# A decoder kernel of Strassen-Winograd products: causal products moved behind the fourth block product, the sixth product summed afresh, gate products moved from GpSimd to VectorE

### What is the reference?

```python
z = gelu(h @ w_in)                      # 1024 x 4096
u, v = split(z, 2)
v = layer_norm(v) * ln_g                # over 2048 features
ws = tril(w_s)                          # 8 groups of 128 x 128
sv = einsum('gts,bnsge->bntge', ws, v) + b_s
y = (u * sv) @ w_out
```

### What does the change do?

Three edits, all for n = 2 and 3.

1. `mini(n, "c11")` moves from ahead of position 3 to behind the second unit of position 4. Position 5 now begins a fresh sum, because the causal product takes the banks that held position 3. `snap(n, 2)`, which saves position 3, moves ahead of the first split of position 5. DVE gets one new operation of 128 x 2048, `block_of["c12"] += block_of["c22"]`, which puts position 3 back into c12; `add_block` of c22 and c12 waits for it.
2. The order of `normalise` on ACT is now c11, c12, c22, c21: c11 and c22 stand at later places, c12 at an earlier one, c21 where it was.
3. The gate products leave POOL for DVE's queue. A block's gate is now eight operations of DVE in a row. The gate of c11 stands behind `split_low(n, 5, 1)`, that of c22 behind `next_low(n, 1)`, that of c12 behind `next_low(n, 2)` instead of behind `next_low(n, 3)`, and that of c21 stays whole behind the second split of position 1.

```diff
-                    start, stop = k == 0 and pos in CHAIN_START, k == 3
+                    starts = pos in CHAIN_START or (pos == 5 and kind(n) == "u")
+                    start, stop = k == 0 and starts, k == 3
...
-                    if pos == 3 and kind(n) == "u":
...
-                        mini(n, "c11")
...
+                        if pos == 4 and k == 1 and kind(n) == "u":
...
+                            mini(n, "c11")
...
                 split_high(n, 4, 2)
+                if kind(n) == "u":
+                    normalise(n, "c11")
                 split_high(n, 4, 3)
 
+                if kind(n) == "u":
+                    snap(n, 2)
                 split_high(n, 5, 0)
...
+                if blk in ("c12", "c22") and kind(n) == "u":
+                    dve.wait_ge(p5_added, n - 1)
...
+            def gate(n, blk):
+
+                gate_sum(n, blk, 0)
+                gate_sum(n, blk, 1)
+                gate_product(n, blk, 0)
+                gate_sum(n, blk, 2)
+                gate_product(n, blk, 1)
+                gate_sum(n, blk, 3)
+                gate_product(n, blk, 2)
+                gate_product(n, blk, 3)
...
                 split_low(n, 5, 1)
+                if kind(n) == "u":
+                    gate(n, "c11")
                 sum_t(n, 3)
                 split_low(n, 5, 2)
...
+                    nc.vector.tensor_tensor(block_of["c12"], block_of["c12"], block_of["c22"], ALU.add)\
+                      .then_inc(p5_added, 1)
                 split_low(n, 5, 3)
```

More of the change, by code:

```diff
@@ L93, in block_piece, with norm_count @@
     return 16 * n + 4 * BLOCKS.index(blk) + m + 1
+def norm_count(n, blk, m):
+    return 16 * (n - 2) + 4 * ["c11", "c12", "c22", "c21"].index(blk) + m + 1
 def s_sum(n, i):
@@ L278, in trunk @@
         relued = sem("relued")
+        p5_added = sem("p5_added")
         acted = sem("acted")
@@ L1021, in single @@
                     high_combo(n, "s4")
+                if kind(n) == "u":
+                    normalise(n, "c12")
                 split_high(n, 5, 3)
@@ L1031, in single @@
                 split_high(n, 6, 2)
+                if kind(n) == "u":
+                    normalise(n, "c22")
                 split_high(n, 6, 3)
@@ L1271, in count_v, with gate_sum @@
                       .then_inc(ln_counted, 1)
-            def gate(n, blk, m):
+            def gate_sum(n, blk, m):
                 fb = int(blk[2]) - 1
@@ L1421, in single @@
                     low_combo(n, "s4")
+                if kind(n) == "u":
+                    for kept in (2, 3):
+                        for bank in set_of(slot(n, kept)):
+                            emptied(dve, ("product", n, kept), bank)
+                    nc.vector.tensor_tensor(block_of["c12"], block_of["c12"], block_of["c22"], ALU.add)\
+                      .then_inc(p5_added, 1)
                 split_low(n, 5, 3)
@@ L1437, in single @@
                 if kind(n) == "u":
-                    gate(n, "c22", 0)
-                    gate(n, "c22", 1)
+                    gate(n, "c22")
                 next_low(n, 2)
                 if kind(n) == "u":
-                    gate(n, "c22", 2)
-                    gate(n, "c22", 3)
+                    gate(n, "c12")
                 next_low(n, 3)
@@ L1456, in double @@
                     split_pair_low(d, 0, 5)
-                    for m in range(4):
-                        gate(3, "c21", m)
+                    gate(3, "c21")
                     split_pair_low(d, 0, 6)
@@ L1572, in _ @@
                                     pattern=[[0, GROUPS], [-1, P]], channel_multiplier=1).then_inc(ws_masked, 1)
[L1573 to L1578, removed]
-                            emptied(pool, ("product", n, 6), bank)
-                        else:
-                            pool.wait_ge(acted, acted_count(n, blk, m))
-                        emptied(pool, ("mini", n, blk), bank)
-                        nc.gpsimd.tensor_tensor(block_of[blk][:, m, :], scratch[:, j % 2, :], block_of[blk][:, m, :],
-                                                ALU.mult).then_inc(gated, 1)
 _INS = ["x", "norm1_g", "norm2_g", "mlp_w1", "mlp_w2", "final_g", "a_w_in", "a_ln_g", "a_ws", "a_bs", "a_w_out"]
```

42 lines of the change are left out of this document (18 added, 24 removed).

### Where does the old version spend its time?

How to read it: one execution, slowest core, us unless ns; L and a number is a source line. 1 busy time by engine, 2 the same in 40 slices (tenths; PEclk the granted TensorE clock), 3 DMA queues, 4 the chain that set the end, 5 groups by cost and what they waited for, 6 DMA issues and landing times.

```text
span 1181.0 us, 13087 instructions
## 1 busy us (share of the span) xinstructions
PE 1131.8 (96%) x5129; PEld 939.1 (80%) x5129; DVE 751.6 (64%) x798; ACT 561.5 (48%) x861; POOL 46.4 (4%) x39
## 2 busy tenths in 40 slices
PE   7989999899899979999999999999999999999995
PEld 6768888788778768888878888888878888888884
DVE  4876555545645867664874746547478666677656
ACT  7645344453344324455656544564553333333443
POOL 0000000105013200000000000000000000000000
PEclk8999999999899989999999999999999999999998
DMA  8045053342485595314053653544889165233213
GB/s 321 1 143 178 25 193 140 143 143 107 164 303 210 174 389 202 143 72 138 6 179 107 213 179 138 179 147 166 294 302 351 64 238 223 92 134 132 107 36 142
DMA packets 75949, 195.37 MB, mean 165 GB/s; under 512 B 3152, under 2 KB 4208, under 8 KB 68976
## 3 DMA queue, kind: packets, MB, share of 16 engines
q1 hardware_dynamic: 75824, 194.52, 45.5%
q10 hardware_dynamic: 64, 0.02, 0.0%
HBM read 133.71 MB, written 60.82 MB: 165 GB/s over the span
## 4 chain that ended last, share of the span: by engine, by line
PE 82%; DVE 7%; ACT 4%; DMA 3%; issue 2%; POOL 1%; SPq 0%; DVEq 0%; ACTq 0%; POOLq 0%
PE banks L374 27%; PE banks L378 26%; PE banks L379 26%; PE banks L429 1%; DVE left_and_right L1177 1%; DVE rows L1311 1%; PE banks L447 1%; POOL rows L1583 1%; DVE ring_low L1141 1%; DVE s_low L1207 1%; ACT ring_high L807 1%; DMA spare<-v_blocks 1%; DMA sums<-rows 1%; DMA left_and_right<-sums 1%; DVE spare L1311 1%
## 5 line engine op out<-in xcount | busy, mean ns | idle before, releaser
L832 ACT ACTIVATE pair_high<-left_and_right 128x1024 fp32r<-128x1024 f32 x168 | 176.8, 1060 | 277.7 <-PE banks L374 190.2
L1141 DVE TENSOR_TENSOR ring_low<-left_and_right,ring_high 128x512 fp32r<-128x512 f32 x224 | 153.5, 691 | 240.6 <-ACT ring_high L807 240.1
L1149 DVE TENSOR_TENSOR pair_low<-left_and_right,pair_high 128x1024 fp32r<-128x1024 f32 x168 | 205.1, 1232 | 142.7 <-ACT pair_high L832 142.4
L807 ACT ACTIVATE ring_high<-left_and_right 128x512 fp32r<-128x512 f32 x224 | 139.5, 630 | 293.5 <-PE banks L374 190.3
L374 PE MATMUL banks<-pair_high 128*128 128x512 f32 x672 | 263.5, 392 | 9.0 <-DVE pair_low L1149 8.1
L378 PE MATMUL banks<-pair_low,pair_high 128*128 128x512 f32 x672 | 262.6, 391 | 0.0
L379 PE MATMUL banks<-pair_high,pair_low 128*128 128x512 f32 x672 | 262.5, 391 | 0.0
L374 PE MATMUL banks<-s_high,ring_high 128*128 128x512 f32 x384 | 150.6, 392 | 8.3 <-DVE scratch L1283 5.4
L374 PEld LDWEIGHTS banks<-pair_high 128*128 128x128 f32 x672 | 126.8, 189 | 37.2 <-DVE pair_low L1149 9.1
L379 PE MATMUL banks<-s_high,ring_low 128*128 128x512 f32 x384 | 150.2, 391 | 0.0
L378 PE MATMUL banks<-s_low,ring_high 128*128 128x512 f32 x384 | 150.2, 391 | 0.0
(11 more groups left out here) (91 smaller groups left out, 1214.0 us busy)
## 6 DMA issues: line engine op xcount, KB each, us to landing
left_and_right<-sums SPq DMA_DIRECT2D x42, 1024.0 KB, 7.4
sums<-rows SPq DMA_DIRECT2D x36, 1024.0 KB, 5.3
left_and_right<-in_mlp_w_dram SPq DMA_DIRECT2D x36, 1024.0 KB, 6.1
left_and_right<-in_a_w_in_dram SPq DMA_DIRECT2D x20, 1024.0 KB, 5.3
v_blocks<-rows SPq DMA_DIRECT2D x8, 1024.0 KB, 4.4
left_and_right<-in_a_w_out_dram SPq DMA_DIRECT2D x8, 1024.0 KB, 7.3
spare<-v_blocks SPq DMA_DIRECT2D x6, 1024.0 KB, 7.2
sums<-spare SPq DMA_DIRECT2D x6, 1024.0 KB, 4.3
```

The lines of the kernel that those rows point to most:

```text
L807: nc.scalar.activation(ring_high[k][:, :], right_place(n, pos)[:, k, :], ACT.Copy)\
L832: nc.scalar.activation(pair_high[(k + 2) % 4][:, :, :], pair_of(d, pos, k), ACT.Copy)\
L1141: nc.vector.tensor_tensor(ring_low[k][:, :], right_place(n, pos)[:, k, :], ring_high[k][:, :].bitcast(F32), ALU.subtract).then_inc(low_don ...
L1149: nc.vector.tensor_tensor(pair_low[e][:, :, :], pair_of(d, pos, k), pair_high[e][:, :, :].bitcast(F32), ALU.subtract).then_inc(low_done, 1)
```

### How long did it take before?

| | before |
|---|---|
| median of 3 runs | 1185.32 us |
| lowest and highest | 1182.23 and 1185.56 us |
| profiled execution, its time | 1182.71 us |
| profiled execution, its span | 1181.0 us |
| PE, DVE, ACT, POOL busy | 96%, 64%, 48%, 4% |
| mean granted clock of PE | 0.985 |

### Faster or slower?

Faster: a run takes 1.3% less time than it did.

The changed kernel takes **1169.68 us** (median of 4 runs, 1167.71 to 1171.24), the kernel before, measured beside it, 1184.57 us. The ratio is 0.9867, with a 95% interval of 0.9846 to 0.9887: 15 us or 1.3% faster. The profiled execution took 1170.25 us, with a span of 1168.5 us.

A forecast was written before the change was run, and what follows sets the result against it. The prediction took PE, busy 96% of the span, as the bound, with time to win only in its idle or slow-clock stretches. 5.0 + 9.6 + 1.0 - 0.4 = 15.2 us gave 1169 us, range 1164 to 1177.

The forecast's parts named there:

- The bound: Whole kernel: PE is busy 96% of the span, so time is won only where it idles or its clock is low.
- n = 2, 5.0 us: From c11's to c22's causal product in n = 2: 46.84 us, of which 5.0 above pure work would go.
- n = 3, 9.6 us: From position 2's end to c22's causal product in n = 3: 51.37 us, 9.6 above pure work would go.
- pure work: In each stretch of n = 2 and 3: 14 units of 2.72 us and one causal product of 3.73, 41.81 us.
- c12 of n = 3, 1.0 us: At the start of double(0): the earlier gate ends PE's waits of 0.49 and 0.27 us and their restarts, 1.0 us.
- c12 of n = 2, nothing: Gate of c12 in n = 2: its last sums end within 0.1 us of before, so no gain; bounds 0.5 us either way.
- New waits, 0.4 us: Positions 5 and 6: DVE's added products and adds leave thin margins, so 0.4 us of new waits in all is allowed.
- the margin: First split of position 6: DVE done at B + 15.9, wanted at B + 16.3, the tightest margin at 0.45 us.
- late splits: Rival: DVE operations cost full durations, so position 6 starts 0.7 us late in each product or worse; 1174 us, chance 0.17.
- The wait in `double(0)`: PE's 6.83 us wait for a left factor from memory stays, some 16 us sooner.
- The gain is given back: Rival at 424.75: fixed-time left factor gives 1184 us; denser traffic gives 1173 to 1177, chance of traffic 0.06.
- The sum: Whole kernel: 5.0 + 9.6 + 1.0 - 0.4 = 15.2 us gained, forecast 1169 us, between 1167.5 and 1170.1.

The follow-up runs named there:

- e3: The changed kernel with the first edit made for n = 3 alone, n = 2 left as before (products on DVE): 1173.69 us, ratio 0.991.
- e2: The changed kernel with only the first two edits; gate products stay on POOL and the other gates where they were: 1171.42 us, ratio 0.9882.
- e4: The changed kernel plus four further DVE products of 128 x 512 behind the gate of c11, results unused: 1174.47 us, ratio 0.9916.
- e5: The changed kernel with double(0)'s first two block sums earlier on DVE and the second stored ahead of the first x block: 1168.7 us, ratio 0.9855.
- e6: e5 with ACT normalising v of c21 one split earlier in double(0): 1167.26 us, ratio 0.9853.
- e7: e6 with the load of left factor 3 ahead of the stores of the third and fourth block sums in SP's queue: 1168.03 us, ratio 0.9852.
- e8: The changed kernel with only e7's SP order, left factor 3's load ahead of the third and fourth stores: 1174.49 us, ratio 0.991.
- e10: The changed kernel with only the x blocks of c22, c12, c21 and final_b moved behind left factor 6's load: 1175.41 us, ratio 0.9904.
- e9: e7 with the x blocks of c22, c12, c21 and final_b moved behind left factor 6's load: 1166.61 us, ratio 0.9837.
- e11: e7 with left factor 4's load moved ahead of the x blocks and final_b: 1163.7 us, ratio 0.9816.
- e1: The changed kernel without the first edit and the new normalise order, keeping only the third edit: 1182.72 us, ratio 0.9978.

### Why was the prediction right?

**The bound.** Idle PE and its restarts were the place to win time: no experiment shows another engine that sets the end where PE does not wait.

**n = 2, 5.0 us.** The stretch gained 5.17, and e3, which brings this stall back, is 4.0 us slower in the median. **n = 3, 9.6 us.** It gained 9.70. The way of counting, stretch less pure work, took in the slow clock. Both stretches came out at 41.67 us, for which 41.81 of pure work had been counted.

**c12 of n = 3, 1.0 us.** 0.95 in all behind c22's product (0.78, and 0.17 in the last wait). e2, without the third edit, takes 411.91 - 353.12 - 6.60 = 52.19 us there, as before, so the 0.78 is this edit's; of the 0.17 no run shows the cause. The step said that both waits end, 0.49 and 0.27 us: only the first did, the second is still there at 369.24. In e2, with the products on POOL, both stand there (0.48 and 0.26). That the size came out right all the same is partly luck. **c12 of n = 2, nothing.** It cost 0.10; a wait of 0.49 us at 278.17 is what is left of it.

**New waits, 0.4 us.** There were none. DVE's queue in position 5 of n = 2 shows how near it was:

```profile
241.82 0.69 DVE L1151 TENSOR_TENSOR ring_low<-left_and_right,ring_high 128x512 fp32r<-128x512 f32 x1 [5.25 <-ACT ring_high L814]
242.43 1.40 DVE L1295 SCALAR_TENSOR_TENSOR scratch<-banks,gains,bias 128x512 f32<-128x512 f32 x2
243.75 0.68 DVE L1310 TENSOR_TENSOR rows<-scratch,rows 128x512 f32<-128x512 f32 x1
...
247.86 2.29 DVE L1187 TENSOR_TENSOR left_and_right<-left_and_right 128x2048 f32<-128x2048 f32 x1
250.06 0.69 DVE L1151 TENSOR_TENSOR ring_low<-left_and_right,ring_high 128x512 fp32r<-128x512 f32 x1
...
255.86 2.00 DVE L1151 TENSOR_TENSOR ring_low<-left_and_right,ring_high 128x512 fp32r<-128x512 f32 x3
```

The gate took 247.86 - 242.43 = 5.43 us, forecast 5.35. The product takes 0.68 us, and the next operation starts 0.66 behind it where that needs a result just made. The low part for position 6 is there at 256.55; PE reaches that unit at 257.0, two units ahead of 262.45. So the margin is 0.45, as forecast. The prediction set against this a rule by which every operation costs its full duration, 0.69 us for a split. Here the operation behind a split of 0.69 us starts 0.61 us after it (241.82 to 242.43) and 0.60 (250.06 to 250.66, the new add), 0.08 us before it ends, so the rival "late splits" fell. The section of the Trainium skill that the prediction cites ("VectorE: DVE Perf Modes", "The DRAIN you can't avoid") says in its next sentences that an operation which is not held starts earlier, and the prediction left that out; these rows start so. e4 shows what late splits would have cost. (The prediction's 21.3 us for 32 products is 20.5 at its own 0.64; DVE was busy for 19.6 us more, products and adds together. No term of the sum hangs on it.)

**The wait in `double(0)`.** "The gain is given back" fell: the wait moved 12.5 us sooner with everything else and shrank by 0.17. Of its cause the prediction saw only one half. It followed the chain and left the traffic a small place, "at most a transfer or so", and took the DMA share ahead of the chain (0.00) as the case against more. That share is the one before the stores, not beside them: after the change it is 1.04 from 401 to 404 and 1.03 from 404.70 to 412.23. The runs show two limits, one behind the other; cure the first and the second holds about the same 6 us. In the table the loads of left factors 3 and 4 are counted from c22's causal product of n = 3, and the stretch runs from there to the short wait in the hidden layer:

| run | left factor 3 issued | left factor 4 issued | waits of PE | stretch | median |
|---|---|---|---|---|---|
| before | 49.1 | 56.2 | 6.83 | 232.98 | 1184.57 |
| the change | 48.0 | 55.3 | 6.66 | 232.02 | 1169.68 |
| e5, sum earlier | 47.4 | 54.3 | 5.68 | 231.33 | 1168.7 |
| e6, and v of c21 earlier | 45.5 | 52.4 | 5.69 | 228.90 | 1167.26 |
| e7, and load 3 earlier | 40.3 | 52.8 | 5.79, one factor later | 230.83 | 1168.03 |
| e8, the change with load 3 ahead | 48.3 | 61.4 | 5.64 and 5.00 | 238.14 | 1174.49 |
| e10, the change with x later | 48.0 | 48.4 | 7.19 and 2.69 | 236.56 | 1175.41 |
| e9, e7 with x later, too late | 40.4 | 45.6 | 3.77, for x | 229.30 | 1166.61 |
| e11, e7 with load 4 earlier | 40.3 | 45.5 | 1.39 | 225.27 | 1163.7 |

e7 alone even took back 1.9 us of what e6 had gained; the gain came only when left factor 4 went ahead too.

**The sum.** 15.2 us forecast, 15.7 in the stretches, 14.9 in the medians. I put 1169 between a time made from one execution (1167.5) and one made from the median (1170.1), and 1169.68 lies there; off the 1184.57 measured beside the change, 15.2 us gives 1169.4. That the profiled execution after lost 3.2 us of clock elsewhere was not foreseen; without the stretches one would have read 12.5 us and looked for a loss that the change did not make.

### What carries over to other kernels?

Where PE idles for a short product between two long ones, look for a place where the banks that it needs are free and its inputs have long landed, even if that costs another engine an add; price it as the stretch less pure work, not as the wait. When a wait ends at a load, check two things at once, what stands ahead of it in the issuing queue and how many bytes stand ahead of it in the DMA engines. Then look at the next load too: here a cure for one load alone left the wait (e5, e7) or added a second (e8, e10), and both loads early took it away (e11). Bytes postponed must land in a gap that the trace shows, and before their own reader.

### What was not expected of the hardware?

**The same idle time costs the clock in one execution and not in another.** Before n = 2 both kernels run the same code, and PE idles 2.94 us at the same place in both. In the windows behind that wait and behind a later one of 2.42 us, the kernel before kept the full clock:

```profile
62.40:66.40 4.00, 3.99 (x18) 3.33 (x19) 2.69 (x3) 0.69 (x2) 0.00 (x0) 1.00 0.85 218
90.00:94.00 4.00, 4.00 (x19) 3.34 (x18) 1.99 (x2) 3.49 (x4) 0.00 (x0) 1.00 0.50 192
```

After the change the same stretches ran partly at the lower level (1.2 of 2.4 GHz):

```profile
62.40:66.40 4.00, 4.00 (x11) 3.13 (x12) 2.63 (x2) 0.00 (x0) 0.00 (x0) 0.57 0.86 217
90.00:94.00 4.00, 4.00 (x12) 3.14 (x11) 1.38 (x3) 0.66 (x2) 0.00 (x0) 0.60 0.83 262
```

Each cost some seven matmuls' time. All thirteen profiles have both waits. The clock fell behind the first in eleven of them, all but the kernel before and e1, and behind the second in four (the change, e5, e6 and e10). A third wait of 2.42 us, in the hidden layer, has the same code behind it: from there to the next wait the profiles take 273.5 to 273.6 us, but 275.1 to 275.2 in e2, e6, e9, e10 and e11; in the 4 us behind it the granted clock was 0.67 in e11 (from 591.82) and 1.00 in the change (from 599.81). So a difference of two profiled spans can mislead by 3 us, and it would explain some of the 4 us by which runs of one kernel differ; a stretch between two marks that both profiles share, with none of these waits in it, does not have the error. What decides it stays open: no run here varied it.

**A wait can be conserved.** In the change and in e7 the DMA engines are full, at about 400 GB/s, from 400 to 420 us, and a load issued 7.7 us sooner (e7, counted from c22's causal product) moved the wait of 6 us by one left factor without shortening it.
